# First pair of the v projection multiplied in plain f32 on unsplit weights, squares folded on VectorE, neighbour's block loaded later

## The diff under test

Chunks 0 and 1 (the first pair of v) are no longer split. TensorE multiplies the raw f32 weights by `x_g`, which is x times the gain and not yet normed, in plain f32, 8 matmuls of 130 columns per chunk; VectorE multiplies the pair's sums by the spread 1/rms (kept in `rstd_b`, with the scale of the weights) when it takes them from PSUM, and ScalarE has no `low_sums` for it. The normed x goes to a tile of its own, `x_n`, since `x_g` must stay. The squares of each half of x are folded from four tiles to two on VectorE, so TensorE sums 8 instead of 16 operands; VectorE no longer makes `w_lo` of chunk 0 ahead of the variance. The spread matmuls come after the first two matmuls of chunk 0. ScalarE makes the high parts of x ahead of those of the weights from chunk 2. `xp` is loaded behind chunk 4 instead of 2, its high part is made at c == 3 instead of 2, and it is squared (ScalarE) and split (VectorE) at c == 4 instead of 3. Raw buffers of chunks 0 and 1 come free when TensorE has multiplied them, the others with `w_lo` as before.

```diff
@@ -89,6 +89,9 @@
 
 RAW, RING, AHEAD = 8, 8, 7
 
+WHOLE_PAIRS = 1
+WHOLE = 2 * WHOLE_PAIRS
+
 
 def split_by(c):
 
@@ -115,7 +118,12 @@
 def highs(c):
 
     by_vector = sum(high_by_vector(n) for n in range(c + 1))
-    return c + 1 - by_vector, by_vector
+    return c + 1 - WHOLE - by_vector, by_vector
+
+
+def lows(c):
+
+    return c + 1 - WHOLE
 
 
 class Chain:
@@ -189,6 +197,7 @@
         r_sq = region(ACTB)
         sq = place("sq", [P, KT, TT], F32, r_sq)
         vn = place("vn", [P, D], F32, r_sq)
+        x_n = place("x_n", [P, KT, TT], F32, r_sq)
         sq_2 = place("sq_2", [P, KT, TT], F32, r_sq)
         r_ga, r_gb = region(ACTB), region(ACTB)
         ga, gb = place("ga", [P, KT, TT], F32, r_ga), place("gb", [P, KT, TT], F32, r_gb)
@@ -342,7 +352,10 @@
             def load(c):
 
                 if c >= RAW:
-                    sp.wait_ge(lo_ready, c - RAW + 1)
+                    if c - RAW < WHOLE:
+                        sp.wait_ge(chunk_used, c - RAW + 1)
+                    else:
+                        sp.wait_ge(lo_ready, lows(c - RAW))
                 sp.dma_start(raw[:, c % RAW], weights[c]).then_inc(w_in[c % RAW], 16)
 
             for half in range(2):
@@ -350,7 +363,7 @@
                 sp.dma_start(x[:, ks, :], x_own[:, ks, :]).then_inc(x_in[half], 16)
             for c in range(NCHUNK):
                 load(c)
-                if c == 2:
+                if c == 4:
                     sp.dma_start(xp[:, :, :], x_prev).then_inc(xp_in, 16)
                 if c == 5:
                     sp.dma_start(mask_col[:, :], prev_mask.to_broadcast([P, 1])).then_inc(small_in, 16)
@@ -404,17 +417,17 @@
                 ks = slice(half * KH, (half + 1) * KH)
                 act.wait_ge(x_in[half], 16)
                 nc.scalar.activation(x_sq[:, ks, :], x[:, ks, :], ACT.Square).then_inc(x_squared, 1)
-            for c in range(3):
-                high(c)
             for n in range(KT // 2):
                 ks = slice(2 * n, 2 * n + 2)
                 act.wait_ge(x_g_ready, n + 1)
-                copy(x_cat[:, ks, 0, :], x_g[:, ks, :]).then_inc(x_hi, 1)
-            for c in range(3, split_by(-1)):
+                copy(x_cat[:, ks, 0, :], x_n[:, ks, :]).then_inc(x_hi, 1)
+            for c in range(WHOLE, split_by(-1)):
                 high(c)
 
             def take_out(p):
 
+                if p < WHOLE_PAIRS:
+                    return
                 act.wait_ge(chunk_used, LAST_CHUNK[p] + 1)
                 if p >= LOWS:
                     wait_added(act, p - LOWS)
@@ -540,10 +553,10 @@
 
             for c in range(NCHUNK):
                 p, p_next = pair_end(c), pair_start(c)
-                if c == 2:
+                if c == 3:
                     act.wait_ge(xp_gained, 1)
                     copy(xp_hi[:, :, :], xp_g[:, :, :]).then_inc(xp_high, 1)
-                if c == 3:
+                if c == 4:
                     nc.scalar.activation(xp_sq[:, :, :], xp[:, :, :], ACT.Square).then_inc(xp_squared, 1)
                 if p_next is not None:
                     early(p_next)
@@ -614,38 +627,46 @@
                 ks = slice(half * KH, (half + 1) * KH)
                 dve.wait_ge(x_in[half], 16)
                 tt(x_g[:, ks, :], x[:, ks, :], gain_s[:, G1, ks].unsqueeze(2).to_broadcast([P, KH, TT]), ALU.mult).then_inc(x_gained, 1)
-            rest(0)
+                dve.wait_ge(x_squared, half + 1)
+                k = half * KH
+                tt(x_sq[:, k:k + 2, :], x_sq[:, k:k + 2, :], x_sq[:, k + 2:k + 4, :], ALU.add).then_inc(x_folded, 1)
             variance(0, B_STAT)
-            rest(1)
             dve.wait_ge(spread_done, 1)
             dve.wait_ge(x_gained, 2)
 
             def normed(n):
                 ks = slice(2 * n, 2 * n + 2)
-                tt(x_g[:, ks, :], x_g[:, ks, :], spread_of(B_STAT).unsqueeze(1).to_broadcast([P, 2, TT]), ALU.mult).then_inc(x_g_ready, 1)
+                tt(x_n[:, ks, :], x_g[:, ks, :], spread_of(B_STAT).unsqueeze(1).to_broadcast([P, 2, TT]), ALU.mult).then_inc(x_g_ready, 1)
 
             def x_low(n):
                 ks = slice(2 * n, 2 * n + 2)
                 dve.wait_ge(x_hi, n + 1)
-                tt(x_cat[:, ks, 1, :], x_g[:, ks, :], x_cat[:, ks, 0, :].bitcast(F32), ALU.subtract).then_inc(x_split, 1)
+                tt(x_cat[:, ks, 1, :], x_n[:, ks, :], x_cat[:, ks, 0, :].bitcast(F32), ALU.subtract).then_inc(x_split, 1)
 
             normed(0)
             normed(1)
             x_low(0)
             normed(2)
             x_low(1)
+            keep_spread(0, B_STAT, W_SCALE)
             normed(3)
             to_16(x_16[:, 0:KH, :], x_cat[:, 0:KH, 0, :]).then_inc(x_16_ready, 1)
             x_low(2)
             x_low(3)
             to_16(x_16[:, KH:KT, :], x_cat[:, KH:KT, 0, :]).then_inc(x_16_ready, 1)
-            for c in range(2, low_by(-1)):
+            for c in range(WHOLE, low_by(-1)):
                 rest(c)
 
             def add(p):
 
                 stage, j = STAGE_OF[p], p - FIRST[STAGE_OF[p]]
-                dve.wait_ge(low_out, p + 1)
+                if p < WHOLE_PAIRS:
+                    dve.wait_ge(chunk_used, LAST_CHUNK[p] + 1)
+                    dve.wait_ge(rstd_b_ready, 1)
+                    tt(dest(p), ps[:, slot(p):slot(p) + 2, 0:TT], rstd_b[:, :].unsqueeze(1).to_broadcast([P, 2, TT]),
+                       ALU.mult).then_inc(added, 1)
+                    return
+                dve.wait_ge(low_out, p + 1 - WHOLE_PAIRS)
                 if stage == "up" and j >= TMP:
                     dve.wait_ge(relu_ready, j - TMP + 1)
                 highs_ = ps[:, slot(p):slot(p) + 2, 0:TT]
@@ -672,7 +693,7 @@
 
                 wait_added(dve, FIRST["up"] + n)
                 if n == 0:
-                    dve.wait_ge(rstd_b_ready, 1)
+                    dve.wait_ge(rstd_b_ready, 2)
                 if n >= RELU:
                     dve.wait_ge(r_split, n - RELU + 1)
                     dve.wait_ge(r_hi, n - RELU + 1)
@@ -1019,7 +1040,7 @@
                 out = ps[:, B_KV, j * CW:(j + 1) * CW]
                 for half in range(2):
                     c = c0 + half
-                    pe.wait_ge(lo_ready, c + 1)
+                    pe.wait_ge(lo_ready, lows(c))
                     for i in range(KH):
                         k = half * KH + i
                         mm(out, xp_hi[:, k, :], w_hi[:, c % RING, i, :], start=(k == 0), stop=False)
@@ -1033,6 +1054,7 @@
                 if p == NORM_1[0]:
                     pe.wait_ge(xp_squared, 1)
                     pe.wait_ge(x_g_ready, KT // 2)
+                    pe.wait_ge(rstd_b_ready, 1)
                     for k in range(KT):
                         last = mm(ps[:, B_STAT, 2:3], xp_sq[:, k, :], ones[:, :], start=(k == 0), stop=(k == KT - 1))
                     last.then_inc(prev_ss, 1)
@@ -1179,10 +1201,25 @@
 
             pe.wait_ge(const_ready, 1)
             for half in range(2):
-                pe.wait_ge(x_squared, half + 1)
-                sums(0, x_sq, B_STAT, range(half * KH, (half + 1) * KH), KT - 1)
-            spread(0, B_STAT)
-            for c, (p, half) in enumerate(CHUNKS):
+                pe.wait_ge(x_folded, half + 1)
+                sums(0, x_sq, B_STAT, (half * KH, half * KH + 1), KH + 1)
+
+            def whole(c, k):
+
+                for j in range(2):
+                    last = mm(ps[:, slot(c // 2) + j, 0:TT], raw[:, c % RAW, k % KH, j * P:(j + 1) * P], x_g[:, k, :],
+                              start=(k == 0), stop=(k == KT - 1))
+                if k % KH == KH - 1:
+                    last.then_inc(chunk_used, 1)
+
+            for c in range(WHOLE):
+                pe.wait_ge(w_in[c % RAW], 16)
+                pe.wait_ge(x_gained, c % 2 + 1)
+                for k in range(c % 2 * KH, (c % 2 + 1) * KH):
+                    whole(c, k)
+                    if c == 0 and k == 0:
+                        spread(0, B_STAT)
+            for c, (p, half) in list(enumerate(CHUNKS))[WHOLE:]:
                 if half == 0:
                     between(p)
 
```

More of the change, by code:

```diff
@@ L295, in build_step @@
         low_out, added = sem("low_out"), sem("added")
+        x_folded = sem("x_folded")
         x_squared, x_g_ready, prev_ss, prev_var, prev_rstd = (sem(n) for n in ("x_squared", "x_g_ready", "prev_ss", "prev_var", "prev_rstd"))
```

## What the kernel has to compute

```python
def rmsnorm(x, g):
    xf = x.astype(jnp.float32)
    y = xf * lax.rsqrt(jnp.mean(xf * xf, axis=-1, keepdims=True) + EPS)
    return (y * g.astype(jnp.float32)).astype(x.dtype)

def in_proj(x, ln1_g, w_in):
    xn = rmsnorm(x, ln1_g)
    h = xn @ w_in
    u, v, q, k, va, ga, gb = jnp.split(h, IN_OFFSETS, axis=-1)
    ...
```

## Baseline

| | |
|---|---|
| time, median of 3 runs | 282.73 us (282.2 to 283.59) |
| the profiled execution | 283.12 us, span of its slowest core (3) 281.4 us |
| spans of the eight cores | 274.0 to 281.4 us |
| busy share, slowest core | PE 91%, PEld 86%, DVE 83%, ACT 73%, POOL 22% |
| granted clock, slowest core | 0.905 |
| data | 73.07 MB by DMA, mean 260 GB/s |

### Profiler output for the unedited kernel

The page is one execution under the profiler, slowest core; times in us unless marked ns, Lnnn a source line. Parts: engine busy times, 40 slices in busy tenths (PEclk is TensorE's granted clock), DMA queues, the critical chain, the costliest instruction groups (busy, mean ns, idle before and its releaser), DMA issues.

```text
span 281.4 us, 6273 instructions; the slowest of 8 cores (274.0 to 281.4 us)
## 1 busy us (share of the span) xinstructions
PE 256.7 (91%) x2434; PEld 241.6 (86%) x2434; DVE 234.4 (83%) x358; ACT 204.5 (73%) x331; POOL 62.4 (22%) x81
## 2 busy tenths in 40 slices
PE   3278999999999999799999997999999999999972
PEld 3268999899897988589999986999999999999971
DVE  1379969779997999864999969999999999989912
ACT  4468675685999999954856786767998969676600
POOL 3220080091005300012400020021442222053511
PEclk9999988999889999957988997998888899889997
DMA  6989999997878477993877673999999998999202
GB/s 174 308 293 277 327 300 290 317 334 197 294 225 307 181 240 245 294 293 103 280 264 217 230 274 97 299 321 348 335 328 319 291 336 276 293 339 358 108 0 76
DMA packets 21389, 73.07 MB, mean 260 GB/s; under 512 B 3024, under 2 KB 3408, under 8 KB 21360
## 3 DMA queue, kind: packets, MB, share of 16 engines
q1 hardware_dynamic: 21216, 72.66, 79.2%
q10 hardware_dynamic: 144, 0.02, 0.0%
HBM read 71.86 MB, written 1.06 MB: 259 GB/s over the span
## 4 chain that ended last, share of the span: by engine, by line
PE 78%; DVE 9%; issue 4%; ACT 3%; DMA 3%; POOL 1%; SPq 0%; POOLq 0%; DVEq 0%; ACTq 0%
PE ps L1202 44%; PE ps L1209 21%; DVE w_lo L582 5%; DMA raw<-weights 3%; PE ps L998 2%; PE ps L1096 2%; ACT w_hi L385 1%; PE ps L1078 1%; ACT x_cat L385 1%; PE ps L1025 1%; PE ps L1026 1%; PE ps L1029 1%; PE ps L1068 1%; PE ps L1037 1%; POOL rstd L889 1%
## 5 line engine op out<-in xcount | busy, mean ns | idle before, releaser
L582 DVE SCALAR_TENSOR_TENSOR w_lo<-raw,w_hi 128x1024 f16<-128x1024 f32 x132 | 165.9, 1279 | 6.7 <-ACT w_hi L385 6.3
L385 ACT ACTIVATE w_hi<-raw 128x1024 fp32r<-128x1024 f32 x129 | 133.5, 1050 | 21.3 <-DMA raw<-weights 20.9
L1202 PE MATMUL ps<-x_cat,w_hi 128*128 128x260 f32 x608 | 98.7, 309 | 2.7 <-DVE x_cat L630 1.5
L1202 PEld LDWEIGHTS ps<-x_cat,w_hi 128*128 128x128 f32 x608 | 84.4, 207 | 5.0 <-issue 3.2
L1209 PE MATMUL ps<-x,w_lo 128*128 128x130 f16 x608 | 52.0, 233 | 1.9 <-DVE w_lo L582 1.9
L1209 PEld LDWEIGHTS ps<-x,w_lo 128*128 128x128 f16 x608 | 37.9, 103 | 5.7 <-DVE w_lo L582 2.1
L385 ACT ACTIVATE low_sums<-ps 128x260 f32<-128x260 f32 x54 | 20.1, 373 | 30.3 <-PE ps L1209 30.3
L1202 PE MATMUL ps<-r_cat,w_hi 128*128 128x260 f32 x256 | 40.0, 301 | 0.0
L1202 PEld LDWEIGHTS ps<-r_cat,w_hi 128*128 128x128 f32 x256 | 34.1, 199 | 0.0
L919 POOL TENSOR_TENSOR r_cat<-relu,r_cat 128x260 fp32r<-128x260 f32 x16 | 15.1, 948 | 35.7 <-ACT r_cat L385 35.6
L1209 PE MATMUL ps<-r,w_lo 128*128 128x130 f16 x256 | 21.1, 227 | 0.0
(11 more groups left out here) (184 smaller groups left out, 305.9 us busy)
## 6 DMA issues: line engine op xcount, KB each, us to landing
raw<-weights SPq DMA_DIRECT2D x132, 512.0 KB, 6.6
x<-x_own SPq DMA_DIRECT2D x2, 260.0 KB, 3.3
y_out<-y SPq DMA_DIRECT2D x2, 260.0 KB, 2.1
xp<-x_prev SPq DMA_DIRECT2D x1, 512.0 KB, 11.6
mix_w<-sgu_t SPq DMA_DIRECT2D x1, 512.0 KB, 8.1
mix_b<-sgu_b SPq DMA_DIRECT2D x1, 512.0 KB, 12.1
kv_out<-kv SPq DMA_DIRECT2D x1, 260.0 KB, 6.0
kt_dec<-cache_kt SPq DMA_DIRECT2D x1, 128.0 KB, 4.8
```

The costliest lines, as they stand in the source:

```text
L385: return nc.scalar.activation(dst, src, ACT.Copy, scale=scale)
L582: stt(out=w_lo[:, c % RING], in0=raw[:, c % RAW], scalar=W_SCALE, in1=w_hi[:, c % RING].bitcast(F32), op0=ALU.mult, op1=ALU.subtract).then ...
L1202: mm(ps[:, slot(p) + j, 0:2 * TT], w_hi[:, c % RING, i, j * P:(j + 1) * P], x_[:, k, :, :].rearrange("p a t -> p (a t)"), start=(k == 0), ...
```

## A guess before measuring

TensorE was taken as the bound from the sums of xp's squares on; of the 5.7 us earlier start, 4.4 would remain at chunk 4 and 1.5 to the end: 282.7 - 1.5 = 281.2 us, range 278.6 to 283.8.

## Measured

Slower: a run takes 1.4% more time than it did.

The changed kernel takes 284.91 us (median of 18 runs, the kernel before 282.5 us beside it). The ratio is 1.0136, with a 95% interval of 1.0106 to 1.0166: slower by 1.4%, 3.8 us.

A forecast was written before the change was run, and what follows sets the result against it.

The forecast's parts named there:

- The early start: Plain f32 pair on TensorE from about 10.1 us, ending near 16.3; chunk 2 then starts 5.7 us earlier than 22.02.
- Its price: Plain pair on TensorE: 16 matmuls (32 records) about 3.8 us at the higher clock level, estimated 6 us early on.
- Chunk 4: TensorE's chunk 4, waiting for VectorE's add of the first pair, moves from 26.02 to about 21.6 us, 4.4 us earlier.
- The sums of xp's squares: On TensorE ahead of chunk 6: ScalarE free at about 26.4 us, sums start near 27.5, 1.5 us earlier.
- From there to the end: Behind the sums TensorE is the bound (40.00 of 40.00 us busy), so the 1.5 us gain should last.
- The rival named in the forecast: Chunk 10 lands about 28.5 us, squaring at 30, TensorE idles before chunk 6, rest 2 us later: 284.5 us; slower: 0.15.

## Looking back

### Why the prediction was wrong

The main cause of the 1.4%: ScalarE squares the neighbour's block xp one chunk later in its queue, behind the high part of weight chunk 10, which cannot be made until that chunk has landed, and TensorE stands idle ahead of chunk 6 until the squaring is done: 4.4 us in the median of the cores, 0.2 before. With only the place of the work on xp in the queues of ScalarE and VectorE put back, the kernel took 1.0027 of the time before (0.9984 to 1.007) instead of 1.0136; with only the load put back it stayed at 1.0127; and the moves of xp alone, in the kernel before, made that 1.0101. Each step in turn:

- **The early start (right at its end, by two misses that cancel).** It was forecast that the plain pair would start at about 10.1 us, take about 6, and end near 16.3, so that chunk 2 starts 5.7 us earlier than before. Measured on the slowest core: chunk 2 at 16.34 us instead of 22.02. But the pair started at 8.46 us, since chunk 0 landed at 8.0 us there (10.0 in the trace before; medians over the cores 8.0 and 8.8), and took 7.9 us with the spread in it. That the sum came out is luck. Its price came from matmuls of one column, 0.24 us each; those of the pair, with 130 columns, started 0.43 us apart up to 15.6 us and 0.22 us apart behind that, so the size for the higher pace was sound, and nearly all of the pair ran at half that pace.
- **Chunk 4 (right).** Forecast 21.6 us, measured 21.69 (26.02 before), behind VectorE's add of the first pair.
- **The sums of xp's squares (the step that failed).** The forecast counted ScalarE's queue by its own work (nine weight chunks of 1.05 us, xp's high part, one low_sums), had it free at 26.4 us, and put the sums at 27.5 us; late DMA stood there only as a remark. Measured on the slowest core, this work sums to 10.9 us and the first of these high parts began at 13.89 us, so by work alone ScalarE would have been free at 24.8 us (an estimate); it was free at 32.98. The sums start at 31.0 us in the median of the eight cores, on the slowest core at 34.07. The queue is paced by the landing of the chunk ahead of the squaring, not by ScalarE's work, in every kernel that ran (medians of the cores, us):

| kernel | last chunk ahead of the squaring | it lands | squaring starts | sums start | first matmul on the keys and values before | ratio |
|---|---|---|---|---|---|---|
| before | 9 | 25.0 | 26.4 | 28.0 | 33.1 | 1 |
| changed | 10 | 28.0 | 29.9 | 31.0 | 39.2 | 1.0136 |
| changed, xp's load back | 10 | 27.3 | 29.1 | 30.2 | 38.9 | 1.0127 |
| before, with xp's moves | 10 | 27.1 | 28.3 | 29.4 | 37.6 | 1.0101 |
| changed, places in the queues back | 9 | 25.2 | 26.2 | 27.9 | 34.2 | 1.0027 |
| changed, all of xp back (4 cores) | 9 | 25.1 | 26.3 | 27.4 | 35.2 | 1.0026 |
| changed, squaring ahead of 8 and 9 | 7 | 22.6 | 23.6 | 25.3 | 32.8 | 0.9918 |

  In these medians the squaring starts 1.0 to 1.9 us behind that landing, in every kernel. In the changed kernel it starts 3.5 us later than before: 1.8 us is the step from chunk 9 to chunk 10 (25.0 and 26.8 us in the trace before), 1.2 us is that chunk 10 itself landed later than it had (28.0), though it was issued earlier (16.4 us instead of 20.2), and 0.5 us is ScalarE's own work behind the landing. Why chunk 10 landed later is open; with only xp's load put back it landed at 27.3. xp itself had been in memory since 16.2 us on the slowest core of the changed kernel; it is the order of the queue that makes it wait till 32.98. The Trainium skill, "TensorE: Matmul & The Clock Gate", section "Architectural detail: the array is 16× 32×32, not 1× 128×128", calls the queues of ScalarE and VectorE strict FIFO; these rows agree, as the squaring waited till 32.98 us with its operand there since 16.2.

- **The early start is not kept even in the old order.** The forecast took 1.5 us of it as lasting. With xp's work back in its old places TensorE still began chunk 2 some 5 us earlier, and its sums started at 27.9 us, where they had been at 28.0: chunk 9 landed at 25.0 us before and at 25.2 with TensorE early. When the squaring and xp's high part were moved ahead of the high parts of chunks 8 and 9, and xp's load and splitting put back, the kernel came to 0.9918 (0.9887 to 0.9948). So there was a gain to be had, and the wait behind DMA held it.
- **The clock (left out of the forecast).** The stretch from the start of the sums to the keys and values, the same instructions in both, took 5.1 us before and 8.2 us after, between the medians of the table. On the slowest core the granted clock was 0.50 from 34 to 38 us, the 1.2 GHz level, after TensorE had been busy 0.43 us in the eight before; the sums took 3.57 instead of 1.90 us. The length goes with the granted clock in that stretch in both kernels: the six cores of the kernel before at 1.00 took 4.7 to 4.8 us, its two at 0.77 and 0.73 took 6.0 and 6.3, two of the changed kernel at 0.73 took 6.3, and two at 0.50 took 8.9. So of the 6.1 us by which the keys and values came late, 3.0 are the later sums and 3.1 the slower stretch. The Trainium skill, "TensorE: Matmul & The Clock Gate", section "Part 1: The HAM clock gate (the "warmup" mystery)", says that the array runs at half rate after idling and at the full rate after sustained work; the rows agree, with 0.50 behind the idle eight us and 1.00 where TensorE had been busy 7.98 of 8.00. The clock's part was read from traces: filling 5 us of the idle time with unread matmuls left idle time over and the ratio at 1.0144, so the clock's share was not isolated by a run.
- **From there to the end (not settled).** The forecast had everything behind chunk 6 move as it is, since TensorE is the bound. Of the 6.1 us, 4.6 are left at the end of the median core. Between 45 and 270 us the eight cores of the profiled execution of the kernel before had a granted clock of 0.90 to 0.95, those of the changed kernel 0.98. That execution is not typical: over its whole span its cores read 0.905 to 0.946, those of 39 other executions of the same kernel, taken beside the experiments, 0.95 to 0.98. So the missing 1.5 us may belong to that one execution and not to the change; nothing here settles it.
- **The rival named in the forecast** had this mechanism: chunk 10's DMA late, the squaring at 30 instead of 27.78 us, TensorE idle, 284.5 us in the end. The measured 284.91 is close to it, but in part by luck. Its own shift of 2.2 us on 282.7 gives 284.9; on the slowest core, for which its figures stand, the squaring came at 32.98, 5.2 us later, and in the median of the cores 3.5 us later (29.9 instead of 26.4); and it had no term for the clock. The fault was to weigh it as the unlikely case, and the range (278.6 to 283.8) left it out.

### What to carry to other kernels

In a queue that runs in order, an instruction starts no earlier than the arrival of every operand ahead of it: before moving work one place back, look up when the load of the item it now follows lands, and not only how long the engine works. A start that comes earlier on one engine is worth nothing until the next wait that hangs on the data stream is moved as well; here moving one 1.04 us squaring, with xp's high part, from behind chunk 10 to behind chunk 7 (load and splitting of xp in their old places) turned 1.4% slower into 0.8% faster. And idle time on TensorE is counted with the stretch behind it at the lower clock level; in the traces here that was 3 us on top of 3.

### What the runs showed of the hardware

- The landing of one queued 512 KB chunk varies much from core to core. On core 3 of the changed kernel chunk 5, issued at 5.3 us, landed at 17.8, and chunk 6, issued at 7.2, at 26.1 us, while DMA moved 297 GB/s between 22 and 26 us. Over the eight cores chunk 6 landed between 19.3 and 26.1 us (20.1 to 22.7 before). The cores on which it landed after 22 us (0, 3 and 7) are the ones with the longest spans, 283.3 to 285.3 us; cores 1, 2 and 5, where it landed by 19.9, have the shortest, 275.5 to 278.3 us. Whether the change makes the spread wider is open: with the idle time filled it was as wide (20.5 to 26.2 us), with xp's places in the queues back it was 19.6 to 22.9.
- A plain f32 matmul of 130 columns is not dear where TensorE would wait otherwise: the 14 of them behind the spread took 5.72 us on core 3 of the changed kernel, 0.41 us each, and 4.12 us (0.29 each) on core 5 of the kernel with the queue places back. The profile reads a granted clock of 1.00 over both stretches, yet the matmuls start 0.43 us apart at first and 0.22 us apart from 15.6 us on (core 3) and from 12.9 us on (core 5). So in the first microseconds of these traces the clock column does not show the pace, and the times of single instructions have to be read.
- The recorded sums with one column took 1.90 us for eight matmuls, 0.24 us each, where those of the plain pair with 130 columns started 0.22 us apart: in plain f32 the number of columns, at these sizes, did not set the time.
